# A mixture-of-experts tail: the last set's blocks weighted when copied out, and their scatters summed in PSUM

### What does this kernel compute?

```python
def moe_swiglu(x, w_router, we_gate, we_up, we_down):
    logits = jnp.einsum('btd,de->bte', x, w_router).astype(jnp.float32)
    top_val, top_idx = lax.top_k(logits, TOP_K)
    top_w = jax.nn.softmax(top_val, axis=-1)
    gates = jnp.sum(top_w[..., None] * jax.nn.one_hot(top_idx, N_EXPERTS, dtype=jnp.float32), axis=-2)
    out = jnp.zeros_like(x)
    for e in range(N_EXPERTS):
        out = out + gates[..., e:e + 1] * swiglu(x, we_gate[e], we_up[e], we_down[e])
    return out
...
        xp = layer_norm(DEEPNORM_ALPHA * xp + fp, ln_ffn_g[layer], ln_ffn_b[layer])
        xs = layer_norm(DEEPNORM_ALPHA * xs + fs, ln_ffn_g[layer], ln_ffn_b[layer])
```

### What was edited?

For the three blocks of the last set:

- With the gather, TensorE also multiplies `pick` by the block's column of gates, which gives one gate per slot in a column of PSUM; ScalarE copies it to `slot_gate`.
- ScalarE's copy of the block's result out of PSUM multiplies each row by its slot's gate.
- The scatters of the three blocks accumulate in PSUM, in two banks for each token tile: 4 and 5, 0 and 1, 6 and 7. The scatters of the first block to finish are placed ahead of the last block's final down matmuls, the others behind them.
- VectorE adds each tile's two banks to `o_or_acc` in one instruction. It reads the count of overflow blocks ahead of these additions.

The scatters of the other sets are as before.

```diff
         if step[0] == "D" and MOE_STEPS[step[1]][2] == STAGES - 1:
-            fresh = [("scatter", step[2], t) for t in range(T)]
-    return out + ready + fresh
+            if MOE_STEPS[step[1]][0] != SETS[-1]:
+                fresh += [("scatter", step[2], t) for t in range(T)]
+    return with_sums(out + ready + fresh)
+
+
+LAST = [b for b, (pos, _) in enumerate(BLOCK_LIST) if pos in SETS[-1]]
+SUM_BANK = (4, 0, 6)
+
+
+def with_sums(steps):
+
+    ends = [n for n, x in enumerate(steps) if x[0] == "D" and x[2] in LAST and MOE_STEPS[x[1]][2] == STAGES - 1]
+    done = [steps[n][2] for n in ends]
+    sums = [[("sum", b, t) for t in ((0, 1, 2) if b == done[-1] else (0, 2, 1))] for b in done]
+    return steps[:ends[-1]] + sums[0] + steps[ends[-1]:] + sums[1] + sums[2]
...
+            def gates_of_slots(b, x):
+
+                for t in range(T):
+                    last = pe.matmul(b, pick[0:ROWS[t], t, :], gate_of[0:ROWS[t], t, x:x + 1], start=t == 0, stop=t == T - 1)
+                return last
...
-            def scatter_rows(b, pT, y, t, h):
+            def scatter_rows(b, pT, y, t, h, start=True, stop=True):
...
-                return pe.matmul(b[0:ROWS[t], :], pT[rows, t * P:t * P + ROWS[t]], y[rows, :], start=True, stop=True)
+                return pe.matmul(b[0:ROWS[t], :], pT[rows, t * P:t * P + ROWS[t]], y[rows, :], start=start, stop=stop)
...
-                    turn_pick(pair_bank(u + 1)).then_inc(pb_full, 1)
+                    last = turn_pick(pair_bank(u + 1))
+                    if step[1] in LAST:
+                        last = gates_of_slots(pair_bank(u + 1)[:, CH - 1:CH], step[1])
+                    last.then_inc(pb_full, 1)
...
+                elif step[0] == "sum":
+                    _, b, t = step
+                    order = [x[1] for x in MOE_ORDER if x[0] == "sum" and x[2] == t]
+                    pe.wait_ge(y_copied, Y_AT[b] + 1)
+                    if b == order[0] and t == 0:
+                        pe.wait_ge(e_used, GU_ALL)
+                        pe.wait_ge(pb_act, PB_ACT_ALL)
+                        pe.wait_ge(added, ADD_ALL)
+                    elif b == order[0] and t == 1:
+                        pe.wait_ge(y_copied, max(Y_AT[x] for x in LAST if Y_BANK[x] in (0, 1)) + 1)
+                    for h in range(2):
+                        last = scatter_rows(bank(SUM_BANK[t] + h), pickT[PICK_PLACE[b]], y_sb[Y_AT[b] % 3], t, h,
+                                            b == order[0], b == order[-1])
+                    if b == order[-1]:
+                        last.then_inc(summed, 1)
 
             pe.wait_ge(plan_ready, 1)
+            pe.wait_ge(sums_added, T)
...
-                    act.copy(pickT[PICK_PLACE[b]], bank(6 + (u + 1) % 2)[:, 0:TOK]).then_inc(pb_act, 1)
+                    last = act.copy(pickT[PICK_PLACE[b]], bank(6 + (u + 1) % 2)[:, 0:TOK])
+                    if b in LAST:
+                        at = LAST.index(b)
+                        last = act.copy(slot_gate[:, at:at + 1], bank(6 + (u + 1) % 2)[:, CH - 1:CH])
+                    last.then_inc(pb_act, 1)
...
-                    act.copy(y_sb[Y_AT[b] % 3], bank(Y_BANK[b])).then_inc(y_copied, 1)
+                    if b in LAST:
+                        at = LAST.index(b)
+                        act.activation(y_sb[Y_AT[b] % 3], bank(Y_BANK[b]), ACT.Copy, scale=slot_gate[:, at:at + 1])                           .then_inc(y_copied, 1)
+                    else:
+                        act.copy(y_sb[Y_AT[b] % 3], bank(Y_BANK[b])).then_inc(y_copied, 1)
...
             count = v.value_load(plan[0:1, 0:1], min_val=0, max_val=SPILL)
+            for t in range(T):
+                acc = o_or_acc[0:ROWS[t], t, :]
+                v.wait_ge(summed, t + 1)
+                v.tensor_tensor(acc, acc, psum[0:ROWS[t], SUM_BANK[t] * CH:(SUM_BANK[t] + 2) * CH], ALU.add).then_inc(sums_added, 1)
+            v.wait_ge(sums_added, T)
```

More of the change, by code:

```diff
@@ L457, in hybrid_decode_step @@
         sb_bias_rows = sb("sb_bias_rows", [P, LAYERS])
+        slot_gate = sb("slot_gate", [P, len(LAST)])
         stats = sb("stats", [P, 2, 8])
@@ L574, in hybrid_decode_step @@
         pick_ready = sem("pick_ready")
+        summed, sums_added = sem("last_sums_done"), sem("last_sums_added")
         e_gu, e_exp, e_used, e_down = sem("expert_gate_up"), sem("expert_exp"), sem("expert_used"), sem("expert_down")
```

### Where does the old version spend its time?

How to read it: one execution, slowest core, us unless ns; L and a number is a source line. 1 busy time by engine, 2 the same in 40 slices (tenths; PEclk the granted TensorE clock), 3 DMA queues, 4 the chain that set the end, 5 groups by cost and what they waited for, 6 DMA issues and landing times.

```text
span 2016.9 us, 24774 instructions
## 1 busy us (share of the span) xinstructions
PE 1830.1 (91%) x9976; PEld 863.8 (43%) x9976; DVE 659.4 (33%) x1055; ACT 294.9 (15%) x661; POOL 44.9 (2%) x88
## 2 busy tenths in 40 slices
PE   8998789999999998789799989889989999999992
PEld 4555334877435565334233333332333344233340
DVE  0155634434112155634422122214130412422315
ACT  0056232100000066231000000010000001000000
POOL 0020000000000020000000000000000000000000
PEclk9999879999999999788799989899999999999995
DMA  8397968999988397968189999997898999989950
GB/s 295 123 314 258 303 218 300 338 386 356 388 311 270 117 300 257 310 191 301 54 311 383 396 360 391 392 339 297 319 392 325 371 375 396 363 332 367 391 201 25
DMA packets 240566, 610.90 MB, mean 303 GB/s; under 512 B 13506, under 2 KB 16578, under 8 KB 237378
## 3 DMA queue, kind: packets, MB, share of 16 engines
q1 hardware_dynamic: 236482, 537.71, 74.1%
q0 software_dynamic: 3968, 71.57, 9.3%
HBM read 603.34 MB, written 72.74 MB: 335 GB/s over the span
## 4 chain that ended last, share of the span: by engine, by line
PE 80%; DVE 10%; DMA 5%; ACT 3%; issue 3%; SPq 0%; DVEq 0%; ACTq 0%
PE psum L1271 23%; PE psum L1308 11%; PE psum L1164 9%; PE psum L964 6%; PE psum L918 5%; PE psum L1195 4%; PE psum L966 3%; PE psum L1132 3%; DMA ring<-in_we_down 3%; PE psum L1031 2%; PE psum L1315 2%; PE psum L1249 2%; DVE q_or_o L1945 2%; DMA ring<-in_we_gate 1%; PE psum L1262 1%
## 5 line engine op out<-in xcount | busy, mean ns | idle before, releaser
L1271 PE MATMUL psum<-ring,kv_or_h 128*64 128x512 f32 (+1 forms) x2560 | 500.5, 548 | 7.4 <-DMA ring<-in_we_gate 5.3
L1271 PEld LDWEIGHTS psum<-ring,kv_or_h 128*64 128x64 f32 x2560 | 186.1, 139 | 307.9 <-issue 280.6
L1308 PE MATMUL psum<-ring,kv_or_h 128*64 128x512 f32 x1120 | 246.7, 595 | 10.6 <-ACT kv_or_h L1575 8.3
L1164 PE MATMUL psum<-xT,ring 128*128 128x288 f32 (+2 forms) x768 | 171.6, 386 | 0.7 <-ACT xT L1414 0.7
L1164 PEld LDWEIGHTS psum<-xT,ring 128*128 128x128 f32 x768 | 137.4, 190 | 34.5 <-ACT xT L1414 1.0
L918 PE MATMUL psum<-ident,ring 128*128 128x128 f32 (+1 forms) x952 | 131.7, 285 | 20.9 <-ACT ring L1400 15.8
L1308 PEld LDWEIGHTS psum<-ring,kv_or_h 128*64 128x64 f32 x1120 | 79.6, 137 | 159.2 <-issue 146.4
L1944 DVE TENSOR_SCALAR q_or_o<-q_or_o 128x512 f32<-128x512 f32 (+2 forms) x48 | 18.0, 374 | 396.5 <-ACT q_or_o L1567 396.5
L918 PEld LDWEIGHTS psum<-ident,ring 128*128 128x128 f32 (+1 forms) x952 | 105.2, 144 | 68.9 <-issue 35.4
L1400 ACT COPY ring<-psum 128x512 f32<-128x512 f32 (+1 forms) x240 | 122.2, 579 | 70.8 <-PE psum L918 70.6
L1945 DVE RECIPROCAL q_or_o<-q_or_o 128x512 f32<-128x512 f32 (+2 forms) x48 | 130.5, 2720 | 1.6
(11 more groups left out here) (228 smaller groups left out, 1364.7 us busy)
## 6 DMA issues: line engine op xcount, KB each, us to landing
ring<-in_we_gate SPq DMA_DIRECT2D x56, 2048.0 KB, 14.9
ring<-in_we_up SPq DMA_DIRECT2D x56, 2048.0 KB, 16.6
ring<-in_we_down SPq DMA_DIRECT2D x56, 2048.0 KB, 14.3
ring<-in_cache_sb_k SPq DMA_DIRECT2D x128, 256.0 KB, 4.4
ring<-in_cache_sb_v SPq DMA_DIRECT2D x128, 256.0 KB, 4.0
out<-in_cache_swa_k POOLq DMA_DIRECT2D x16, 2040.0 KB, 11.2
out<-in_cache_swa_v POOLq DMA_DIRECT2D x16, 2040.0 KB, 12.0
ring<-in_w_in SPq DMA_DIRECT2D x12, 2048.0 KB, 19.6
```

What stands on the lines that cost most here:

```text
L1164: last = pe.matmul(bank(2 + 2 * (f % 2) + a)[:, cols], w[:, k, j * P:(j + 1) * P], xTv[:, k, cols], start=k == 0, stop=k == KD - 1)
L1271: last = pe.matmul(b[BT * h:BT * h + BT, 0:width], x[:, k % FPC, k // FPC, :], moving, start=k == 0, stop=k == KD - 1)
L1308: last = pe.matmul(b[BT * h:BT * h + BT, :], hT_of[:, j, half, :], f[:, h * CH:(h + 1) * CH], start=first and half == 0 and j == 0, stop=f ...
```

### What were the times without the change?

| what | before |
|---|---|
| median time | 2020.9 us |
| the profiled execution | 2018.82 us, span 2016.9 us |
| granted TensorE clock, mean | 0.945 |
| PE / PEld busy | 1830.1 us (91%) / 863.8 us (43%) |
| DVE / ACT busy | 659.4 us (33%) / 294.9 us (15%) |
| HBM read / written | 603.34 MB / 72.74 MB, 335 GB/s |

### Did it help?

The kernel now needs 0.95% less time.

The kernel after takes 2003.93 us (median of four runs, 1998.23 to 2007.45), against 2022.64 us for the kernel before in the same comparison. The ratio is 0.9905, 95% interval [0.9888, 0.9922], which is 19.2 us less (15.8 to 22.6). The profiled execution of the kernel after is the longest of its four, 2007.45 us with a span of 2005.6 us.

What follows compares the result with a forecast made beforehand. The prediction took a chain of scatters and additions without overlap to bound the kernel's end. Additions ending 19.8 us earlier, plus 0.9 for the count's read, less 2.5 for gates, gave 18.2 us: 2002.5 us, between 1998.5 and 2006.5.

Steps and rivals of the forecast that it cites:

- A chain of turns sets the end: Kernel's end: nine scatters each wait for VectorE's additions on banks 6 and 7, 29.95 us from 1965.93 to 1995.88.
- The half clock at the end comes from TensorE's waits: Kernel's end: TensorE mostly waits, clock falls to 0.50, scatters take 1.9 to 2.1 us; without long pauses it stays high.
- The additions end 19.8 us earlier: Kernel's end: three additions of 1024 columns, estimated 1.2 us each, end at about 1976.1 us instead of 1995.88.
- The placing of three scatters ahead of the last down matmuls: Kernel's end: three scatters go first, behind the same copy, 2.7 us at about 0.9 us each.
- The read of the count: Between last addition and layer normalization, 5.6 us: the read moves ahead of the additions, about 0.9 us more gained.
- The gates of slots cost 2.5 us: Last set's three blocks, TensorE the limit: six weight loads each at 0.14 us or somewhat more, about 2.5 us lost.
- a clock that falls early: Risk kept outside the sum, no place given: it would cost some 3 to 8 us of the gain.

### Why was the prediction right, and where it missed?

**The main cause.** The change is 19.2 us faster (15.8 to 22.6) because TensorE and VectorE no longer take turns on one pair of PSUM banks at the end. That it is the taking of turns, and not the number of additions, is shown by the kernel before with nothing changed but three pairs of banks for the last nine scatters: with all 18 weighted additions kept it went from 2020.91 to 2006.58 us (ratio 0.9927 [0.9908, 0.9947]), and the stretch from the last down matmuls' release to the layer normalization fell from 39.1 to 22.3 us. The full change brings that stretch to 17.6 us. Of the 16.8 us that the banks gave, some 5.5 us are TensorE's clock, which stayed full; the rest are waits that are gone.

**A chain of turns sets the end: right.** The prediction said that each scatter waited for the two additions before it. The 18 additions took 28.7 us from first to last on one pair of banks and 11.9 us on three pairs.

**The half clock at the end comes from TensorE's waits: right.** The prediction said that the clock would stay high there, as TensorE has no long pause. With matmuls of no use put into the waits of the kernel before, the last scatter took 1.05 us and not 1.92 us at a granted clock of 1.00 and not 0.50, and the kernel took 2016.42 us (ratio 0.9977 [0.9963, 0.9991]). So 5.5 us of the old end was clock. The Trainium skill, TensorE: Matmul & The Clock Gate, section Part 1: The HAM clock gate, says that the throttled state is the default and that activity releases it. By that rule filling the waits must help even though the filling computes nothing, and the trace agrees.

**The additions end 19.8 us earlier: nearly right.** Measured against the release of the last copy, they end at 14.2 us (1972.61 to 1986.84) for a forecast 13.75 us, and for 33.5 us before: 19.3 us. Three scatters in a row take 3.1 us, not the estimated 2.7 us; three additions take 3.47 us, not 3.6 us.

**The placing of three scatters ahead of the last down matmuls.** The forecast listed it in the chain and gave it no gain. With those three put behind, the stretch was 17.4 us and not 17.6 us, so it has none: TensorE did not pause here, and the order of its own work moved nothing.

**The read of the count: right in itself, too small as a term.** Forecast 0.9 us; put back alone it costs 0.93 us. But the gap between the last addition and the layer normalization fell by 2.23 us, from 5.59 to 3.36 us, because the six passes of the loop that are not taken also became shorter, from about 0.71 to 0.53 us each and from 1.10 to 0.59 us for the first. The cause of that is open: it is not where the read stands.

**The gates of slots cost 2.5 us: the step that failed.** To weight a block when it is copied out, the change has TensorE do six more weight loads with one-column matmuls behind the block's gather. The prediction put them at 2.5 us for the three blocks. The instructions were priced well, 0.84 us for each of three blocks at full clock. What was missed is that in every trace that has them, TensorE's clock falls to 0.50 during the gather of the third block, which then takes 4.5 to 4.9 us for 2.9 us. This was so in four of four traces with these matmuls and in none of the four without them, each trace of one execution. In the profiled execution of the kernel after, half clock held from about 1706 to 1716 us, and the stretch from the first gather to the down matmuls behind the third was 6.6 us longer than before. It took 45.0 us in three of the traces with the small matmuls and 41.9 us in the fourth, for 37.8 to 38.4 us without. Timed as the only addition to the kernel before, they cost 5.9 us, 3.4 to 8.1 (2026.72 us, ratio 1.0029 [1.0017, 1.0040]). The claim that the clock stays high was made for the end, where it holds. The prediction did name a clock that falls early, at 3 to 8 us of the gain, but kept it out of its sum and did not look for it where the change adds work.

**Why the total came out all the same: in part luck.** The forecast was 20.7 us gained at the end less 2.5 us for the gates: 18.2 us. The traces and runs give 21.5 us at the end less about 5.9 us: 15.6 us, just under the measured interval of 15.8 to 22.6 us, with a gain that was under-sized by 0.8 us and a cost that was under-sized by 3.4 us. What fills the 3.6 us up to the measured 19.2 us is not shown. It can lie in the price of the gates: the changed kernel with a constant in their place gained 22.2 us (1998.98 us, ratio 0.9890 [0.9868, 0.9912]), only 3.0 us more than with them, with intervals that overlap. Single runs of the kernel after lie up to 9.2 us apart, and the kernel before was itself measured at 2022.64 us after the 2020.9 us that the forecast started from. So the 1.4 us between the forecast of 2002.5 us and the measured 2003.93 us do not show that its terms were right. The stretch at the end does repeat: it took 17.6 us in both kernels that have the change's end unaltered, with the gates and without.

**What is not settled.** How the small matmuls of the first two blocks, the last of which end some 16 us ahead of the third gather, bring the clock down in it. They are weight loads with one column each, six in 0.84 us, so TensorE streams next to nothing meanwhile; they also shift what comes later. Where in time the gather starts is not it alone: from 1702.04 us with the small matmuls it ran at half clock, and from 1702.20 us without them, in the kernel with the filled waits, at full clock. No run here tells the two explanations apart.

### What carries over to other kernels?

Where an engine fills a PSUM bank and another empties it, and the two take turns, first give them more banks if some are free. Here that alone, with no arithmetic changed, gave 16.8 of the 21.5 us at the end. Of the other 4.7 us, 2.2 us lie between the additions and the layer normalization, and only some 2.5 us come from fewer additions, which needed gates upstream that cost 5.9 us when timed alone. The whole times do not settle which of the two kernels is faster: 2006.58 us with banks alone against 2003.93 us, with ratios whose intervals overlap. When a change adds small matmuls to a stretch that TensorE bounds, price them by the weight loads that they need, and then look at the granted clock of the tens of microseconds behind them.

### What did the runs show of the hardware that was not expected?

- Six weight loads with one-column matmuls took 0.84 us, three times over: 2.5 us by themselves, and 5.9 us (3.4 to 8.1) in all where they were timed alone. Half clock set in within a gather of 512-column matmuls, behind an idle time of 2.62 us that brought no fall in the kernel before, and held for about 10 us of busy work in three executions and for no more than the gather in a fourth.
- Two engines that share one pair of banks can hold TensorE at half clock for as long as the exchange lasts: 0.50 from 1974 us to the end of the exchange, behind three scatters at full clock. The same exchange with the waits filled, or with three pairs of banks, where TensorE waits 0.2 us at a time, ran at 1.00.
- Two matmuls of 64 rows, one per half of the array's rows and each into its own bank, overlap. At full clock a scatter, two such matmuls of 512 columns each, takes 1.13 us, while two useless matmuls over all 128 rows, of 512 and 256 columns, take 1.56 us for three quarters of the columns. The Trainium skill, TensorE: Matmul & The Clock Gate, section Part 3: Packing small matmuls — row/col tiling, says that tiles of the array can run several matmuls concurrently, and the trace agrees.
- The passes of a VectorE loop whose body is skipped cost about 0.71 us each in one program and 0.53 us in another (the first 1.10 and 0.59 us), and moving the read ahead of the loop did not change that.
